# The order of ScalarE's PSUM copies in the attention of a two-layer hybrid trunk

**Profiler page.** How to read it: one execution, slowest core, us unless ns; L and a number is a source line. 1 busy time by engine, 2 the same in 40 slices (tenths; PEclk the granted TensorE clock), 3 DMA queues, 4 the chain that set the end, 5 groups by cost and what they waited for, 6 DMA issues and landing times. The chain is left out here.

```text
span 1321.9 us, 16365 instructions
## 1 busy us (share of the span) xinstructions
PE 1233.2 (93%) x6112; PEld 598.7 (45%) x6112; DVE 567.3 (43%) x1270; ACT 297.0 (22%) x664; POOL 130.4 (10%) x127
## 2 busy tenths in 40 slices
PE   4999999989979999999998998998979999999996
PEld 1543344456454444444444444556636444444443
DVE  0242313347655344444452442335655444444444
ACT  1301212342131111211213113234212111211120
POOL 0003100022010000000001130003211000000000
PEclk8999899999989999999998999998999999999999
DMA  9887654640059999999976321111006999999996
GB/s 385 326 328 278 232 209 164 230 153 16 1 195 414 407 420 421 425 421 422 416 268 254 123 84 60 64 64 64 17 12 277 410 420 423 422 423 422 424 381 244
DMA packets 50529, 354.27 MB, mean 268 GB/s; under 512 B 7934, under 2 KB 8830, under 8 KB 22286
## 3 DMA queue, kind: packets, MB, share of 16 engines
q1 hardware_dynamic: 42450, 332.85, 62.6%
q0 software_dynamic: 7712, 19.94, 4.2%
q10 hardware_dynamic: 290, 0.44, 0.1%
HBM read 353.69 MB, written 6.86 MB: 273 GB/s over the span
## 5 line engine op out<-in xcount | busy, mean ns | idle before, releaser
L820 PE MATMUL PS<-ringA,hT 128*128 128x512 f32 x672 | 301.7, 604 | 0.3 <-PE PS L820 0.3
L1696 PE MATMUL PS<-raw,tokB 128*32 128x512 f32 (+1 forms) x1472 | 240.8, 594 | 1.5 <-DMA raw<-in_w_up 1.4
L820 PEld LDWEIGHTS PS<-ringA,hT 128*128 128x128 f32 x672 | 126.3, 192 | 167.2 <-issue 166.8
L1981 DVE TENSOR_TENSOR acc<-acc,PS 128x512 f32<-128x512 f32 x192 | 123.3, 683 | 127.6 <-PE PS L1663 123.1
L1696 PEld LDWEIGHTS PS<-raw,tokB 128*32 128x32 f32 (+1 forms) x1472 | 72.4, 123 | 153.9 <-issue 149.1
L1702 PE MATMUL PS<-rawd,ringB 128*32 128x512 f32 (+1 forms) x736 | 125.8, 607 | 0.5 <-ACT ringB L1579 0.5
L1522 POOL DMA_INDIRECT tokB<-h_rows,idxi x38 | 37.9, 996 | 552.9 <-DVEq L1902 475.6
L1663 PE MATMUL PS<-yh,PTb 128*128 128x512 f32 x192 | 88.7, 462 | 0.2
L1991 DVE SCALAR_TENSOR_TENSOR ringB<-PS,gs,ringB 128x256 f32<-128x256 f32 x34 | 16.4, 484 | 148.2 <-ACT ringB L1576 148.2
L1584 ACT ACTIVATE yh<-PS 128x1024 fp32r<-128x1024 f32 x34 | 34.8, 1023 | 195.0 <-PE PS L1663 185.8
L1663 PE MATMUL PS<-yl,PTb 128*128 128x512 f32 x192 | 76.0, 396 | 0.0
(11 more groups left out here) (325 smaller groups left out, 1403.2 us busy)
## 6 DMA issues: line engine op xcount, KB each, us to landing
raw<-in_w_up SPq DMA_DIRECT2D x64, 2048.0 KB, 16.5
rawd<-in_w_down SPq DMA_DIRECT2D x64, 1024.0 KB, 15.2
late<-in_w_ada SPq DMA_DIRECT2D x30, 1024.0 KB, 6.7
ringA<-in_w_in SPq DMA_DIRECT2D x28, 1024.0 KB, 7.0
raw<-in_w_up SPq DMA_DIRECT2D x32, 512.0 KB, 9.8
gate<-in_w_ada SPq DMA_DIRECT2D x10, 1024.0 KB
wide<-in_w_ada SPq DMA_DIRECT2D x4, 2048.0 KB, 15.8
ringA<-in_w_out SPq DMA_DIRECT2D x8, 1024.0 KB, 4.9
```

Source lines behind the costliest of these rows:

```text
L820: mm = pe.matmul(PS[:, proj_bank(u), :], hT[:, k, t * P:(t + 1) * P], ring[:, s, c * 512:(c + 1) * 512], start=(k == 0), stop=(k == 7))
L1696: mm = pe.matmul(PS[rows, 0, :], hTe[:, k, rows], raw[:, b, i, k, :], start=(k == 0), stop=(k == KC - 1))
L1981: return dve.tensor_tensor(at, at, PS[:, 6 + half, :], ALU.add)
```

**Timings so far.**

| | us |
|---|---|
| median of 3 executions | 1324.19 (1321.82 to 1324.83) |
| the profiled execution | 1323.91 |
| its span in the profile | 1321.9 |
| TensorE busy | 1233.2 (93%) |
| VectorE busy | 567.3 (43%) |
| ScalarE busy | 297.0 (22%) |
| idle time of TensorE before `product`'s matmuls (L905), until ScalarE's copy of turned weights (L685), both layers | 9.0, in 20 pieces |

**Reference program.**

```python
# context block; the latent blocks see 256 latent and 128 cached keys in place of these
s = jnp.einsum('bhqd,bhkd->bhqk', qi, k).astype(F32) * scale
p = jax.nn.softmax(s, axis=-1)
o = jnp.einsum('bhqk,bhkd->bhqd', p, v)                 # neighbourhood attention
w = (p[:, :, 0] - lam * p[:, :, 1]).astype(v.dtype)
o = jnp.einsum('bhqk,bhkd->bhqd', w, v)                 # differential attention
```

**Modification.** ScalarE's copies of a batch's turned weights are issued before, not after, its copy of the projection's result that TensorE finished just in front of them. The other engines' programs are the same.

```diff
                         for i, (g, t) in enumerate(UNITS):
+                            b = i - LATE
+                            if 0 <= b < len(BATCHES):
+                                pt_evac(b)
                             proj_evac(u, g, t)
                             u += 1
-                            b = i - LATE
                             if b == -1:
...
-                            if 0 <= b < len(BATCHES):
-                                pt_evac(b)
                             if 0 <= b + 1 < len(BATCHES):
                                 exps(b + 1)
```

**Forecast.** The prediction took TensorE to set the pace, idle until ScalarE copies the turned weights. Gains of 3 x 0.36 + 7 x 0.15 = 2.1 us gave 1322.1 us, with a range from 1319.8 to 1324.2.

**Effect.** The edit hardly moved the run time (-0.27%).

| | before | after |
|---|---|---|
| median of 18 executions each, us | 1319.97 (1318.31 to 1325.85) | 1316.13 (1313.28 to 1322.44) |
| ratio after/before, 95% interval | | 0.9973 (0.9962 to 0.9984) |
| profiled execution, us | 1323.91 | 1316.35 |
| its span, us | 1321.9 | 1314.6 |
| TensorE busy, us | 1233.2 | 1226.6 |

The change made the kernel faster by 0.27%, 3.6 us, between 2.1 and 5.0 us by the interval; the two medians lie 3.8 us apart.

What follows compares the result with a forecast made beforehand.

Steps and rivals of the forecast that it cites:

- The sum of the waits: Attention batches: 0.36 us gained in three context and 0.15 us in seven latent ones, 2.1 us; nothing in the others.
- a copy starts 0.04 us behind the transposes when ScalarE is free: Turned weights: transposes take 0.50 us (latent) or about 0.29 (context); a free ScalarE starts 0.04 us after them.
- No new wait: Projection's bank: TensorE's last product and next scores take more than the later copy's 0.6 us, so no new wait.
- The way to the slower side: First layer's shared bank: next projection held up some 0.4 us in nine batches, 3.6 us lost, about 1325.7 us.
- the time from which the 2.1 us were taken: Whole kernel: 2.1 us below the 1324.19 of three executions, giving 1322.1 us.
- the stages behind it just start earlier: Stages behind the shortened waits: they just start earlier, with the 2.1 us all on TensorE's path.
- Within 0.2%: Whole kernel: time within 0.2% of the kernel before, chance 0.64.
- faster by over 0.2%: Whole kernel: faster than the kernel before by over 0.2%, chance 0.30.

Runs made afterwards that it cites:

- first trace of before: Profile of the kernel before, unchanged: profiled execution 1323.91 us, span 1321.9 us.
- second trace of before: Profile of the kernel before, unchanged, timed again as if it were a change: 1319.98 us beside 1320.86, ratio 0.9993 (0.9977 to 1.0008).

**Why the prediction was right in the waits and wrong in its time.**

**What caused the gain.** ScalarE's 0.6 us copy of a projection stood ahead of the copy of turned weights that TensorE was waiting for. Moved behind it, it delays nothing, and in ten of the 18 attention batches the product with the values starts 0.38 us (context) or 0.16 us (latent) sooner. That is 2.3 us of TensorE's path: its idle time before these products fell from 9.0 to 6.7 us, and the two attention parts are 2.2 to 2.5 us shorter in every pair of the two traces of each kernel. With the new order in these ten batches alone the kernel took 1318.3 us beside 1320.4 for the kernel before, and with it in the other eight alone 1320.4 beside 1320.4. With a second such copy of each projection ahead of the weights' copies, the products started 6.6 us later in sum and the kernel took 1331.6 us beside 1320.4; with the second copy behind them, 1317.4 us. Of the 3.6 us measured, these 2.3 are shown in their cause; the other 1.3 are taken up under "What stays open".

**The sum of the waits held.** The forecast was 0.36 us in three context batches and 0.15 us in seven latent ones, 2.1 us, with nothing in the other eight. The traces show 1.15 us in the three, 1.12 us in the seven and nothing in the eight. The step "a copy starts 0.04 us behind the transposes when ScalarE is free" put its start 0.33 us (context) and 0.54 us (latent) behind the first transpose, and 0.31 and 0.53 were measured.

**No new wait.** The forecast held that TensorE has enough work to cover the later copy of the projection. It has: in the first layer, where one bank serves all these projections, it is free at least 2.8 us before the next one, and with the copy doubled at least 2.3 us. The way to the slower side, a projection of the first layer held up by the shared bank, did not occur.

**The failed step: the time from which the 2.1 us were taken.** I predicted 1322.1 us, that is 2.1 below the 1324.19 of three executions, with a range from 1319.8; the kernel took 1316.13 us. In 18 executions the kernel before has a median of 1319.97 us, so 4.2 of the 6.0 us by which I was off lie in the starting point. The first trace of before showed why such a level can't be relied on, and I did not read it: from 156 to 169.6 us TensorE ran at 1.2 GHz, and a projection there took 10.14 us instead of 7.13. In the 4 us ahead of the fall it was busy for 2.08 us; in two traces in which the clock did not fall there (one of each kernel) it was busy for 1.74 and 2.13 us of the same stretch, so this busy time alone doesn't tell whether it falls. In the second trace of before the first batch starts at 167.42 instead of 173.87 us, and the span is 1316.7 instead of 1321.9 us. The executions of before lie between 1318.31 and 1325.85 us; a range has to hold that. The Trainium skill, page "TensorE: Matmul & The Clock Gate", Part 1, says of the clock gate that the window over which it watches TensorE is free-running and does not start anew with the kernel, so that the transition varies from run to run. By that rule, the same schedule can meet the gate in one execution and pass it in the next, and the two traces of before fit it: low from 156 to 169.6 us in one, at full clock there in the other.

**A second step that failed: "the stages behind it just start earlier".** This put any change outside the waits at nothing, without a row that shows it. The other 1.7 us of the 6.0 lie here, as far as they aren't noise of the two medians: the medians of the two kernels lie 3.8 us apart, where 2.1 were forecast and 2.3 are shown in the waits. What the recorded executions show of the rest stands under "What stays open".

**The chances.** "Within 0.2%" had 0.64 and "faster by over 0.2%" 0.30; it was faster by 0.27%. The 2.3 us of the waits would be 0.17%, so the less likely outcome came by the part that I had put at nothing.

**What stays open.** The two comparisons of the whole change gave 0.9973 (0.9962 to 0.9984) and 0.9966 (0.9944 to 0.9988), 3.6 and 4.5 us, against 2.3 us in the waits. Both intervals also hold 2.3 us (0.9983), the first at its edge, and two medians of the kernel before differed by 0.9 us. Where the excess lies can be narrowed down. It isn't in the attention, which is shorter by the waits alone and at full clock in both traces of each kernel. In the recorded executions (63 of before, 30 of the change) the change is 2.6 us faster at equal mean granted clock (1.9 to 3.2 us, my estimate by a straight line), and 1.4 us more go with a mean clock of 0.9764 in place of 0.9746. Whether the order raises that clock, by shifting the unchanged stages behind the attention against the moments at which it falls, or whether these executions happened to draw a higher one, is not shown. A fall of the clock behind longer waits within the attention stands in one trace: with the copy doubled ahead of the weights, it fell in two batches, which cost 1.6 and 1.7 us, and these with the 6.6 us of waits are most of the 11 us.

**What to carry to other kernels.**

Where an in-order engine serves two consumers, put first the copy that another engine is idle for, and behind it the one whose result isn't needed for microseconds. What this gave here is not the length of the moved copy (0.6 us, 18 times, would be 10.8) but how long the input of the other had been ready, which a timeline shows in each batch: 0.38, 0.16 or nothing. Before forecasting a time rather than a difference, see whether the trace has long stretches of low clock that another execution may not have, and take the starting level and the range from more than three executions. To see an effect of 2 us behind differences of 5 us in the span, compare the changed stage alone from its first to its last instruction, and compare whole executions at equal granted clock.

**What the runs showed of the hardware.**

- The clock of TensorE fell at places that weren't the same from execution to execution of one kernel. Of the eight traces of these kernels, four have a stretch at 1.2 GHz that begins between 155.9 and 157.3 us and lasts 3.4 to 13.6 us, and four have none there. With the stretch at 1.2 GHz from 156 us, one execution's first batch started 6.5 us later than another's, more than the change brought, and its span was 5.2 us longer.
- ScalarE's PSUM copies overlap each other a little: a copy of 128x512 lasts 0.60 us, but the next one of its queue starts 0.49 us behind its start, and that is what the added copy cost each of the ten batches in which the weights were already waiting (0.49 us).
- With each projection copied twice ahead of the weights, TensorE's longer waits had a price above their own length: first products 6.6 us later in sum, two falls of the clock behind such waits that cost 1.6 and 1.7 us, and a kernel 11 us (7.8 to 16.4 by the interval) slower. In the 4 us ahead of each fall, TensorE's longest idle time was 1.0 and 1.2 us.
